# Turning four latent blocks inside the narrow unit, through two engines' banks

## What was changed

Of the five latent blocks, four are turned inside the narrow unit, ahead of its last piece: blocks 0 and 1 in psTD, copied by VectorE as before, and blocks 2 and 3 in psTA, copied by ScalarE with the gain as its scale. Block 4 is turned after the unit, in psTD. `mla_up` waits for psTA's copies before the projections by `w_uq`, and for psTD's before those by `w_ukv`. ScalarE's copies stand at the beginning of its round for the narrow unit, behind a `split_to` of the narrow unit's own pieces. `PER` follows the counters.

```diff
-PER = dict(hu=0, ta=32, td=30, tdr=18, pja=16, xo=4, s=20, m=20, e=20, c=4, o=16, q=6, rin=6, rout=6, yh=4)
+PER = dict(hu=0, ta=33, td=29, tdr=17, pja=16, xo=4, s=20, m=20, e=20, c=4, o=16, q=6, rin=6, rout=6, yh=4)
 ...
+        def mla_turn(by_act, *blocks):
+            transposes(by_act, [PROJ[:, t, CQ + b * P:CQ + (b + 1) * P] for b in blocks for t in range(TT)])
+
         def mla_norm(l):
-
             pe.wait_ge(cn_ready, l + 1)
-            cq = lambda b, t: PROJ[:, t, CQ + b * P:CQ + (b + 1) * P]
-            for bs in ((0, 1), (2, 3), (4,)):
-                transposes(False, [cq(b, t) for b in bs for t in range(TT)])
+            mla_turn(False, 0, 1)
+            mla_turn(True, 2, 3)
 ...
-            copied()
+            pe.wait_ge(ta_copied, ta.now())
             pe.wait_ge(mla_in, 32 * (l + 1))
             for n, (lo, hi) in enumerate(((0, 512), (512, 768))):
                 pe.wait_ge(pj_copied, 16 * l + 2 + n)
                 proj(3 + n, QK[:, 0:3, :], hi - lo, lambda k: uq[:, k, lo:hi], QR_K)
+            pe.wait_ge(td_copied, td.now())
             for n in range(2):
 ...
+                if u == NARROW:
+                    later.append((3, lambda: mla_norm(l)))
                 unit(l, u, later, bank_free)
                 if u == NARROW:
-                    mla_norm(l)
+                    mla_turn(False, 4)
                     mla_up(l)
 ...
+        def mla_gains(l):
+            act.wait_ge(ta_ready, ta.next())
+            for i, b in enumerate((2, 3)):
+                last = A_(QK[:, b, :], psTA[:, i * S:(i + 1) * S], ACT.Copy, scale=small(l, QN_ + b, 1))
+            last.then_inc(ta_copied, 1)
 ...
             for p, u in enumerate(ORDER):
+                if p == NARROW:
+                    split_to(q + FIRST[p + 1] - 1)
+                    mla_gains(l)
                 split_to(q + FIRST[p + 1] + AHEAD)
 ...
         def mla_gains(l):
-            for bs in ((0, 1), (2, 3), (4,)):
+            for bs in ((0, 1), (4,)):
                 copy_gain([(QK[:, b, :], psTD[:, i * S:(i + 1) * S], small(l, QN_ + b, 1)) for i, b in enumerate(bs)])
```

## The program it belongs to

```python
def rmsnorm(x, g):
    xf = x.astype(jnp.float32)
    xf = xf * lax.rsqrt(jnp.mean(xf * xf, axis=-1, keepdims=True) + RMS_EPS)
    return xf.astype(x.dtype) * g

def mla_attention(c_q, c_kv, k_rope, q_norm, w_uq, kv_norm, w_ukv, positions):
    b, s = c_q.shape[:2]
    q = jnp.einsum('bsr,re->bse', rmsnorm(c_q, q_norm), w_uq)
    ...
    kv = jnp.einsum('bsr,re->bse', rmsnorm(c_kv, kv_norm), w_ukv)
```

## The kernel as it stood

| what | us |
|---|---|
| median of 3 timed runs | 2408.57 |
| lowest and highest | 2407.15, 2410.23 |
| the profiled execution, its own time | 2404.19 |
| its span, first to last instruction | 2402.40 |

### One profiled run, no edit

One profiled execution on the slowest core, in us unless ns is written; L12 is line 12 of the kernel. 1 busy time (PEld: TensorE's weight loads), 2 busy tenths in 40 slices (PEclk: granted clock), 3 DMA queues, 4 the chain that ended last, 5 costly groups with the idle time before them and its releaser, 6 DMA issues.

```text
span 2402.4 us, 31500 instructions
## 1 busy us (share of the span) xinstructions
PE 2271.6 (95%) x12427; PEld 1485.3 (62%) x12427; DVE 849.9 (35%) x1503; ACT 846.7 (35%) x1580; POOL 958.1 (40%) x763
## 2 busy tenths in 40 slices
PE   7999999999999998999998998999999999999996
PEld 5677777876777776878877785444444444444442
DVE  5455433135553434335435431222222222222223
ACT  5344444443444443553335533221121212111111
POOL 5577665885666578886454570000000000000000
PEclk9999999999999999999999998999999999999999
DMA  8667665586776563352234249999999999999996
GB/s 321 279 280 296 264 273 229 197 337 257 281 288 268 217 258 134 140 184 101 105 110 172 88 168 427 425 427 427 429 428 428 429 429 429 429 428 429 428 428 266
DMA packets 60812, 716.63 MB, mean 298 GB/s; under 512 B 11024, under 2 KB 11632, under 8 KB 17184
## 3 DMA queue, kind: packets, MB, share of 16 engines
q1 hardware_dynamic: 58800, 712.25, 72.7%
q10 hardware_dynamic: 1904, 2.86, 0.3%
HBM read 710.85 MB, written 4.24 MB: 298 GB/s over the span
## 4 chain that ended last, share of the span: by engine, by line
issue 40%; PE 16%; DMA 2%; DVE 2%; ACT 1%; DVEq 0%; POOLq 0%; POOL 0%; ACTq 0%
PE bank L387 5%; PE bank L441 2%; PE bank L397 2%; DMA weight_ring<-in_w_in_dram 2%; PE bank L451 1%; ACT w_hi_parts L2532 1%; PE bank L644 1%; PE bank L538 0%; PE bank L546 0%; PE bank L543 0%; PE bank L490 0%; PE bank L492 0%; PE bank L373 0%; PE bank L483 0%; DVE weight_ring L1186 0%
## 5 line engine op out<-in xcount | busy, mean ns | idle before, releaser
L2206 POOL TENSOR_TENSOR weight_ring_parts<-weight_ring,w_hi_parts 128x512 fp32r<-128x512 f32 (+2 forms) x736 | 931.7, 1300 | 455.4 <-ACT w_hi_parts L2532 453.5
L2532 ACT ACTIVATE w_hi_parts<-weight_ring 128x1024 fp32r<-128x1024 f32 (+2 forms) x368 | 376.6, 1042 | 429.7 <-PE bank L2294 172.6
L1541 POOL TENSOR_TENSOR rms_out<-rms_in,minus_half 128x2 f32<-128x2 f32 x2 | 1.4, 697 | 961.7 <-DVE rms_in L1887 948.7
L1624 PE MATMUL bank<-weight_ring,qk_t 128*64 128x512 f32 x1024 | 226.0, 596 | 14.0 <-DMA weight_ring<-in_expert_w_up_dram 14.0
L2283 PE MATMUL bank<-w_hi_parts,h_t_parts 128*128 128x512 f32 (+1 forms) x768 | 214.6, 403 | 2.1 <-ACT w_hi_parts L2532 2.0
L2283 PE MATMUL bank<-w_hi_parts,x_res_parts 128*128 128x512 f32 (+1 forms) x768 | 198.6, 382 | 0.0
L2294 PE MATMUL bank<-weight_ring_parts,h_t_parts 128*128 128x512 f32 (+1 forms) x768 | 193.3, 380 | 0.0
L1624 PEld LDWEIGHTS bank<-weight_ring,qk_t 128*64 128x64 f32 x1024 | 77.4, 138 | 159.6 <-issue 159.6
L2283 PEld LDWEIGHTS bank<-w_hi_parts,h_t_parts 128*128 128x128 f32 x768 | 133.6, 190 | 46.9 <-issue 18.9
L2283 PEld LDWEIGHTS bank<-w_hi_parts,x_res_parts 128*128 128x128 f32 x768 | 140.6, 189 | 29.7
L2294 PEld LDWEIGHTS bank<-weight_ring_parts,h_t_parts 128*128 128x128 f32 x768 | 139.8, 188 | 28.4
(11 more groups left out here) (478 smaller groups left out, 3428.2 us busy)
## 6 DMA issues: line engine op xcount, KB each, us to landing
weight_ring<-in_w_in_dram SPq DMA_DIRECT2D x64, 2048.0 KB, 8.1
weight_ring<-in_ada_w_dram SPq DMA_DIRECT2D x48, 2048.0 KB, 12.4
weight_ring<-in_expert_w_gate_dram SPq DMA_DIRECT2D x32, 2048.0 KB, 26.9
weight_ring<-in_expert_w_up_dram SPq DMA_DIRECT2D x32, 2048.0 KB, 18.6
weight_ring<-in_expert_w_down_dram SPq DMA_DIRECT2D x32, 2048.0 KB, 24.0
weight_ring<-in_w_out_dram SPq DMA_DIRECT2D x24, 2048.0 KB, 8.7
proj<-in_expert_w_gate_dram SPq DMA_DIRECT2D x16, 2048.0 KB, 26.8
proj<-in_expert_w_up_dram SPq DMA_DIRECT2D x16, 2048.0 KB, 16.0
```

What stands on the lines that cost most here:

```text
L1624: last = mm(bank[side][s, :], m.xg[:, 8 * j + k, s], weights(hu + e, 8)[:, k, :], start=j == 0 and k == 0, stop=j == 1 and k == 7)
L2206: last = nc.gpsimd.tensor_tensor(weights(split, True)[:, at], weights(split, False)[:, at], rounded(split)[:, at].bitcast(f32), ALU.subtract)
L2532: A_(rounded(split), weights(split, False), ACT.Copy).then_inc(w_hi_ready, 1)
```

## A guess before measuring

TensorE, busy for 95% of the span, was taken to bound the kernel. Layer 0's 5.80 us and layer 1's 0.42 made 6.2 later, from a median of 2408.57 to 2414.8 us, range 2410.5 to 2418.

## On the chip

About level: a run takes 0.32% more time than it did.

| what | before | changed |
|---|---|---|
| median of six runs each, us | 2409.40 | 2419.36 |
| lowest and highest | 2406.01, 2414.05 | 2414.49, 2422.06 |
| ratio | | 1.0032, 95% interval 1.0020 to 1.0044 |
| the profiled execution, its span | 2402.40 | 2418.08 |

A forecast was written before the change was run, and what follows sets the result against it.

The forecast's parts named there:

- The order on ScalarE: ScalarE's two copies wait behind pieces 20 to 22 and their weights, until 96.42 us in layer 0, 550.63 in layer 1.
- The price of the copies: ScalarE's two copies, 468 ns each, 0.94 us at most, taken as 0.85; then 0.11 to TensorE's first projection.
- The wait for the normed latents: TensorE waits before the last narrow piece: 0.15 us in layer 0, 1.05 in layer 1.
- The start of the projections: TensorE's first projection at 97.38 for 91.58 us in layer 0, and 551.59 for 551.17, 0.42 later, in layer 1.
- The clock: TensorE after the pause: a slow stretch of 1.69 us again in layer 0, full speed in layer 1.
- rival C: A slow stretch in layer 1 as well, 1.7 us more: 7.9 later in all, 2416.5 us; chance 0.17.
- B: Rival: TensorE's clock comes back early in layer 0, so 4.5 us later in all, 2413.1; chance 0.15.
- the longer ramp: Upper bound of layer 0's slow clock on TensorE: 2.39 us, 0.70 more than taken; used for the range's upper end.
- No later wait: TensorE, past layer 0's place, has no later wait that could hide a loss or take away a gain.
- Rival E: The next unit's weights land up to 1.4 us sooner in layer 0: 4.8 later in all, 2413.4; chance 0.08.
- Rival D: ScalarE's copies are done before the weights come, in both layers: 3.0 us sooner, 2405.6; chance 0.08.
- The level of the time: The whole kernel's 6.2 us loss put on the timed runs' median of 2408.57 us, giving 2414.8.

The follow-up runs named there:

- The second run: The changed kernel with ScalarE splitting only up to piece 19 before its two copies, so they precede pieces 20 to 22: 0.9982 of the kernel before.
- the second profile: The changed kernel run once more with nothing altered: 1.0031 of the kernel before, median 2417.47 us.
- e1: The changed kernel, but VectorE copies blocks 2 and 3 and ScalarE has no copy; TensorE's order stays: 0.9982 of the kernel before.
- e5: The kernel before with only blocks 0 and 1 turned inside the narrow unit, the rest after it, all copied by VectorE: 0.9983 of the kernel before.

## Review

### Why the prediction came out as it did

**The order on ScalarE: right, and shown.** The copies were forecast at about 96.4 and 550.6 behind three splits, with nearly 14 and 7 us of idle time before; they stand at 96.95 and 558.37, with 13.81 and 7.29. (In layer 1 the narrow unit itself begins 7.26 later than before; counted from there, the copies come 16.02 us in, forecast 15.54.) The store of the row, from which the order was read, is again put out with the first split, at 94.11. The second run moved the copies ahead by one number and turned the loss into a gain.

**The price of the copies: right.** 0.85 was taken, 0.82 measured; from their end to the first projection 0.11 was taken, and 97.83 - 97.77 = 0.06 measured.

**The wait for the normed latents: right.** 1.05 was forecast in layer 1, 0.94 measured, and it cost nothing here, since the pause for the copies lay behind it.

**The start of the projections: right in layer 0, a little short in layer 1.** From the narrow unit's first product to the first projection layer 0 takes 20.85 where it took 15.06: 5.79 more, forecast 5.80. In layer 1 it is 16.89 for 16.08: 0.81, forecast 0.42. The difference is the weights, which ScalarE took up 13.16 after the unit's beginning in place of 12.68; the copies and the step to the projections came out 0.09 shorter than taken.

**The clock: the term that was mis-sized.** In layer 0 the forecast took 1.69, the stretch of the earlier trace rows, over layer 1's 14.28; it was 16.70 - 14.28 = 2.42, a little over the upper bound that the earlier trace rows gave (2.39); the second profile had 2.04. That the bound lies so near is luck: TensorE had stood for 1.97 us there, not for 8, and the profile gives its granted clock as 1.00 from 25.35 to 30.46, so that those products are slow (0.43 us apart, 0.23 later) by the clock is not shown. In layer 1 the step was "with the clock at full speed as before". There the slow stretch came, 16.01 - 14.28 = 1.73, which is rival C as priced, and as described: the clock fell while the projections ran. So the places lost 6.50 + 2.53 = 9.0 in the first pair of profiles, where the forecast had 6.2; B did not come, and C, given 0.17, describes what happened. On the other side the kernel before loses to the clock in layer 1 too, in one profile of three, which the one profile could not show; against the mean of three the loss is 7.8, and the whole time's 7.7 agrees. The order, the copies and the pause were foreseen; that the total fell well inside the range owes something to before's own slow stretches, since the first pair's 9.0 is more than the 8.6 of the longer ramp and C.

**No later wait: true only as far as the view went.** The empty view ends at 300 us. TensorE does wait later in the kernel before, 4.4 us for VectorE between 300 and 480 us and 29.5 us for the experts' weights after 566 us, so a loss could have hidden there. It did not: the changed kernel waits 30.1 us for those weights, and the whole time lost what the places lost.

**Rival E: no sooner landing.** The next unit's weights took 16.6 us to land in layer 0, where they took 16.5, though the second half was issued 1.1 us later behind the first. What the Trainium skill says (DMA: Bandwidth & Descriptors, "Queues, rings and completion order"), that an engine takes a ring's descriptors in order, agrees with that.

**Rival D, made to happen.** Its 3.0 were near the mark (4.3, interval 1.4 to 7.0), but not its parts: in layer 0 the wait for the evacuation brought its own slow clock and nothing was won, and layer 1 won 1.5 to 2.1 against the first profile of before.

**The level of the time.** The 6.2 on the median shown gave 2414.8; the ratio on the same median gives 2416.3. The changed kernel's own median, 2419.36, lies higher still, above the range's 2418: the single times of either kernel spread by 8 us, and the ratio is the firmer number.

### What to carry to other kernels

Before work is given to an engine because it is idle, read what its next instruction waits for, and where in its program the new work falls: an instruction behind a wait for a DMA waits for that DMA, whatever its own inputs do. A line that is meant to hold the order (here a split up to piece 19) holds nothing when an earlier line has already gone further, so the order is best read from the trace, by an instruction whose inputs were ready long before it ran. When the critical engine trades several short waits for one long one, its clock belongs into the sum.

### What the runs showed of the hardware

How much TensorE lost to the slow clock after a pause in this place: the time from the first projection to the next unit, less 14.21 and less the pause where it lies inside. A pause of 8.55 us lost 2.49 (clock 0.68 over the 7.7 us behind it); 8.49 lost 2.11; 3.07 and 3.05 lost 1.96 and 1.95 (0.64 over 4.8 and 4.7 us behind them); 2.67 and 2.58 lost 1.80 (0.76 over 7 us). But 3.43 and 2.30 us in layer 1 of the two runs with 9 and 2 idle products lost 0.10 each, and 1.93 and 1.21 lost 0.26 and 0.24, all at 1.00. I had counted on a loss for the one long pause only; pauses of 2 to 4 us may lose nearly as much as the long one or next to nothing, and the kernel before shows both in the same place, layer 1, in three profiles. So does the wait for VectorE near 392 us: 2.09 and 2.54 us were followed by a slow stretch, 1.93 in the third profile was not, nor were 2.20 and 2.30 in e1 and e5.

The other surprise was the float32 product: one product of 512 columns, of operands that are not rounded, is two instructions of 0.43 us each on TensorE, 0.86 together, so that the count of instructions in a row (24 for twelve products) is not the count of products in the code.
